# A two-layer hybrid network on one core: state-space products, chunk transposes and chunk states moved between the steps of the second input panel, memory keys' transposes moved into the first

### What does this kernel compute?

```python
def gmlp_mixer(u, v, ws, bs, ln_g):
    vh = layernorm(v.reshape(b, s, GM_HEADS, HEAD_DIM), ln_g.reshape(GM_HEADS, HEAD_DIM))
    vh = vh.reshape(b, nc, GM_CHUNK, GM_HEADS, HEAD_DIM)
    w = jnp.where(causal[None], ws, jnp.zeros_like(ws))
    mixed = jnp.einsum('hts,bcshd->bcthd', w, vh) + bs.T[None, None, :, :, None]
    return u * mixed.reshape(b, s, MIX).astype(u.dtype)

def s5_mixer(u, lam_re, lam_im, b_re, b_im, c_re, c_im, d_skip, log_step, w_glu, b_glu):
    uf = u.astype(f32).reshape(bsz, s, S5_GROUPS, S5_GROUP)
    lam_bar = jnp.exp(lam * step)
    b_bar = ((lam_bar - 1.0) / lam)[..., None] * b_mat
    bu = jnp.einsum('bsgi,gpi->bsgp', uf.astype(jnp.complex64), b_bar)
    _, states = lax.associative_scan(_linear_combine, (a, bu), axis=1)
    y = jnp.einsum('bsgp,gip->bsgi', states, c_mat).real
    y = y + d_skip.astype(f32).reshape(S5_GROUPS, S5_GROUP) * uf
    y = jax.nn.gelu(y.reshape(bsz, s, MIX))
    return (y * jax.nn.sigmoid(y @ w_glu.astype(f32) + b_glu.astype(f32))).astype(u.dtype)

def even_mixer(xn, w_in, w_out, ...):
    z = xn @ w_in
    uv = jax.nn.gelu(z[..., :2 * MIX])
    ya = gmlp_mixer(uv[..., :MIX], uv[..., MIX:], gm_ws, gm_bs, gm_ln_g)
    yb = s5_mixer(z[..., 2 * MIX:], lam_re, lam_im, b_re, b_im, c_re, c_im, d_skip, log_step, w_glu, b_glu)
    return (jnp.concatenate([ya, yb], axis=-1) @ w_out).astype(xn.dtype)
```

### What was edited?

The table products and the chunk transposes and states move between steps 0 to 3 of ev1, the permutation `Vsw` from behind step 1 to behind step 4. The memory keys' transposes go behind step 4 of ev2. In ev0 the permutation back moves from behind step 0 to behind step 2 and the four output banks from behind steps 1 to 4 to behind steps 3 to 6. ScalarE's order of copies follows: the keys' copies go ahead of the weights of ev1, and the weights of ev1 from step 4 on still stand behind the copies of `V`. VectorE builds the scan's factor `rho` ahead of the rotation. PSUM banks are handed out anew. The tables of powers get a buffer of their own (2048 columns), since the memory keys are now written while they are read, and the scratch space of GpSimd's DMA descriptors is set to 8192 bytes.

```diff
--- before.py
+++ after.py
@@ -41,9 +41,10 @@
 def uses_of_banks(layers):
 
     steps = [("kv0", 2), ("kv1", 2), ("rb0", 1), ("kv2", 2), ("kv3", 2), ("bT", 8),
-             ("s5u", 4), ("w", 2), ("memKT", 4), ("uj0", 2), ("uj1", 2), ("uc0", 1), ("uj2", 2),
-             ("uc1", 1), ("uj3", 2), ("uc2", 1), ("uc3", 1), ("V", 4, (0, 1, 2, 3)), ("Vsw", 4, (0, 1, 2, 3)), ("v0", 4, (4, 5, 6, 7)),
-             ("Xp", 4, (4, 5, 6, 7)), ("y", 4, (4, 5, 6, 7)), ("u0", 4, (0, 1, 2, 3)), ("yT", 4), ("mixed", 4), ("glu0", 2), ("yaT", 4), ("glu2", 2), ("out0", 8)]
+             ("s5u", 4), ("memKT", 4, (7, 0, 1, 2)), ("v0", 4, (7, 0, 1, 2)), ("w", 2, (3, 4)), ("uj0", 2, (5, 6)),
+             ("uj1", 2, (3, 4)), ("uc0", 1, (5,)), ("uj2", 2, (6, 3)), ("uc1", 1, (4,)), ("uj3", 2, (5, 6)), ("uc2", 1, (3,)),
+             ("uc3", 1, (6,)), ("V", 4, (4, 3, 5, 6)), ("Vsw", 4, (4, 3, 5, 6)), ("Xp", 4, (7, 0, 1, 2)), ("y", 4, (7, 0, 1, 2)),
+             ("u0", 4, (3, 4, 5, 6)), ("yT", 4), ("mixed", 4), ("glu0", 2), ("yaT", 4), ("glu2", 2), ("out0", 8)]
 
     def attention(l):
         return [(f"xa_norm{l}", 8)] + [(f"{name}{l}", 8, "in turn") for name in ("q", "qT", "sc", "pT", "o", "wo")]
@@ -60,7 +61,7 @@
               ("ycT", 4, O), ("out1", 4, G), ("mo2", 1, O), ("mt3", 3, O), ("mo3", 1, O), ("out1b", 4, O)]
     steps += attention(1) + moe(1)
     first, bank_of, nth_of = {}, [], []
-    used, turn = [0] * 8, {None: 0, G: 0, O: 0}
+    used, turn = [0] * 8, {None: 2, G: 0, O: 0}
     for name, k, *group in steps:
         first[name] = len(bank_of)
         for i in range(k):
@@ -160,6 +161,7 @@
         gate = sb("gate", [P, 2, 4])
         slots = sb("slots", [P, NI], U32)
         idx = sb("idx", [P, 2], U32)
+        powers = sb("powers", [P, 2048])
 
 
         xs = [nc.dram_tensor(f"xs{l}", [T, D], F32).ap() for l in range(2)]
@@ -394,11 +396,10 @@
         dT = sm[0:GI, 96:128]
         B1, B2, BB1, BB2, C1, C2 = [v3(E[4], G, 1024 + 512 * n, 1536 + 512 * n) for n in range(6)]
         xt0 = v3(E[1], KT)
-        diag0, rstd_row0 = hflat[:, 0:512], memKT[:, :, :].rearrange("p a b -> p (a b)")[:, 1280:1792]
+        diag0, rstd_row0 = hflat[:, 0:512], powers[:, 1280:1792]
         xTf = xT[:, :, :].rearrange("p a b -> p (a b)")
         memtok = v3(E[0], 2, 2048, 4096)
         memnT = v3(E[0], 8, 0, 2048)
-        memKTf = memKT[:, :, :].rearrange("p a b -> p (a b)")
         headsel = wsT[0:4, :].rearrange("p (h m) -> p h m", h=4)
 
         xg = [E[1][:, 1024 * n:1024 * n + 1024] for n in range(2)]
@@ -459,7 +460,7 @@
         ropec, ropes = v3(E[3], 4, 2048, 2304), v3(E[3], 4, 2304, 2560)
         dsq, dstd, drec = st[:, 132:164], st[:, 164:196], st[:, 196:228]
         step_, are, th, turn, t8, rho8, Fr, Fi, nr, n1, n2 = [sm[:, 128 + 32 * n:160 + 32 * n] for n in range(11)]
-        mag, Lr, Li, Lt = [v3(memKTf, G, 288 * n, 288 * n + 288) for n in range(4)]
+        mag, Lr, Li, Lt = [v3(powers, G, 288 * n, 288 * n + 288) for n in range(4)]
 
         def t4(lo, k):
             return sm[:, lo:lo + 4 * k].rearrange("p (t k) -> p t k", t=4)
@@ -861,31 +862,30 @@
                                        s5Qn[:, g].rearrange("p j i -> p (j i)"), ident[:])
                 fill(ins, u)
 
-            split_gemm(first["s5u"], "ev2", by_k(xhi), by_k(xlo["ev"]), lambda k: pe.wait_ge(S["xn_ready"], k + 1),
-                       weights_first=True)
-
-            pe.wait_ge(S["s5_tables"], 2)
-            for n in range(2):
-                u = first["w"] + n
-                claim(pe, u)
-                for c in range(4):
-                    for j in range(4):
-                        g = 16 * n + 4 * c + j
-                        ins = pe.matmul(bank(u)[32 * j:32 * j + GI, c * P:(c + 1) * P], BB1[:, g, :], s5PP[:, g, 0:LC, :]
-                                        .rearrange("p k i -> p (k i)"), start=(c == 0), stop=(c == 3),
-                                        skip_group_check=True)
-                fill(ins, u)
-
-            u = first["memKT"]
-            pe.wait_ge(S["even_setup"], 2)
-            for k in range(0, KT, 2):
-                claim(pe, u)
-                for kk in range(2):
-                    for t in range(MT):
-                        ins = pe.transpose(bank(u)[:, kk * NM + t * P:kk * NM + (t + 1) * P],
-                                           memtok[:, t, (k + kk) * P:(k + kk + 1) * P], ident[:])
-                fill(ins, u)
-                u += 1
+            def memory_keys_turned():
+                pe.wait_ge(S["even_setup"], 2)
+                for n in range(4):
+                    u = first["memKT"] + n
+                    claim(pe, u)
+                    for kk in range(2):
+                        for t in range(MT):
+                            ins = pe.transpose(bank(u)[:, kk * NM + t * P:kk * NM + (t + 1) * P],
+                                               memtok[:, t, (2 * n + kk) * P:(2 * n + kk + 1) * P], ident[:])
+                    fill(ins, u)
+
+            def table_products():
+                pe.wait_ge(S["s5_tables"], 2)
+                for n in range(2):
+                    u = first["w"] + n
+                    claim(pe, u)
+                    for c in range(4):
+                        for j in range(4):
+                            g = 16 * n + 4 * c + j
+                            ins = pe.matmul(bank(u)[32 * j:32 * j + GI, c * P:(c + 1) * P], BB1[:, g, :], s5PP[:, g, 0:LC, :]
+                                            .rearrange("p k i -> p (k i)"), start=(c == 0), stop=(c == 3),
+                                            skip_group_check=True)
+                    fill(ins, u)
+
             def chunk_rows(n):
                 taken(pe, first["s5u"] + n)
                 for b in range(2):
@@ -905,13 +905,9 @@
                                        ident[0:NC, 0:NC])
                 fill(ins, u)
 
-            chunk_rows(0)
-            for n in range(1, 4):
-                chunk_rows(n)
-                chunk_columns(n - 1)
-            chunk_columns(3)
-            taken_all(pe, "bT", 8)
-            for n in range(4):
+            def chunk_states(n):
+                if n == 0:
+                    taken_all(pe, "bT", 8)
                 u = first["V"] + n
                 claim(pe, u)
                 taken(pe, first[f"uc{n}"])
@@ -919,6 +915,10 @@
                     ins = pe.matmul(bank(u)[:, g * NC:(g + 1) * NC], s5Q[:, 8 * n + g, :], Uc[:, 8 * n + g, :],
                                     start=(g == 0), stop=(g == 7), skip_group_check=True)
                 fill(ins, u)
+
+            split_gemm(first["s5u"], "ev2", by_k(xhi), by_k(xlo["ev"]), lambda k: pe.wait_ge(S["xn_ready"], k + 1),
+                       weights_first=True, between={4: [(lambda _: memory_keys_turned(), 0)]})
+
             def swapped(n):
                 u = first["Vsw"] + n
                 claim(pe, u)
@@ -947,10 +947,15 @@
                                         start=False, stop=(c == 3), skip_group_check=True)
                 fill(ins, u)
 
-            split_gemm(first["v0"], "ev1", by_k(xhi), by_k(xlo["ev"]), between={1: [(swapped, n) for n in range(4)]})
+            split_gemm(first["v0"], "ev1", by_k(xhi), by_k(xlo["ev"]),
+                       between={0: [(lambda _: table_products(), 0), (chunk_rows, 0)],
+                                1: [(chunk_rows, 1), (chunk_columns, 0)], 2: [(chunk_rows, 2), (chunk_columns, 1)],
+                                3: [(chunk_rows, 3), (chunk_columns, 2)] + [(chunk_states, n) for n in range(3)] +
+                                   [(chunk_columns, 3), (chunk_states, 3)],
+                                4: [(swapped, n) for n in range(4)]})
             split_gemm(first["u0"], "ev0", by_k(xhi), by_k(xlo["ev"]),
-                       between={0: [(swapped_back, n) for n in range(4)], 1: [(chunk_outputs, 0)], 2: [(chunk_outputs, 1)],
-                                3: [(chunk_outputs, 2)], 4: [(chunk_outputs, 3)]})
+                       between={2: [(swapped_back, n) for n in range(4)], 3: [(chunk_outputs, 0)], 4: [(chunk_outputs, 1)],
+                                5: [(chunk_outputs, 2)], 6: [(chunk_outputs, 3)]})
             taken_all(pe, "y", 4)
             for n in range(4):
                 u = first["yT"] + n
@@ -1528,7 +1533,12 @@
                 u = first["bT"] + n
                 await_filled(act, u)
                 evac(act.activation(E[3][:, 512 * n:512 * n + 512], bank(u)[:, :], ACT.Copy), u)
-            weights_between("ev2", "ev1")
+            weights("ev2", RING, KT)
+            for n in range(4):
+                u = first["memKT"] + n
+                await_filled(act, u)
+                evac(act.activation(memKT[:, 2 * n:2 * n + 2, :].rearrange("p a b -> p (a b)"), bank(u)[:, :], ACT.Copy), u)
+            weights("ev1", 0, RING)
             for n in range(2):
                 u = first["w"] + n
                 await_filled(act, u)
@@ -1536,11 +1546,6 @@
```

(15 more changed lines are left out.)

### What did one profiled run look like?

The page is one execution under the profiler, slowest core; times in us unless marked ns, Lnnn a source line. Parts: engine busy times, 40 slices in busy tenths (PEclk is TensorE's granted clock), DMA queues, the critical chain, the costliest instruction groups (busy, mean ns, idle before and its releaser), DMA issues.

```text
span 1174.9 us, 15456 instructions
## 1 busy us (share of the span) xinstructions
PE 1141.5 (97%) x5270; PEld 857.1 (73%) x5270; DVE 699.6 (60%) x1255; ACT 610.4 (52%) x1185; POOL 376.0 (32%) x343
## 2 busy tenths in 40 slices
PE   9998999999999899999999999989999998999998
PEld 5467875788778567777878887778887786677776
DVE  5896444322332788888644992672223318888886
ACT  2553156355633377777625364453465423777773
POOL 1033440564222021112536664253342130211114
PEclk9998899999999999999999999999999999999999
DMA  9524031378101999997722130011311008999968
GB/s 375 216 109 104 10 117 72 110 277 329 72 1 36 367 405 393 385 392 263 168 89 78 72 130 14 1 72 73 143 72 72 1 1 349 396 399 394 385 236 187
DMA packets 35411, 216.35 MB, mean 184 GB/s; under 512 B 9499, under 2 KB 9627, under 8 KB 23296
## 3 DMA queue, kind: packets, MB, share of 16 engines
q1 hardware_dynamic: 23024, 181.02, 39.8%
q0 software_dynamic: 9888, 27.17, 8.0%
q10 hardware_dynamic: 2432, 7.29, 1.6%
HBM read 191.31 MB, written 32.51 MB: 191 GB/s over the span
## 4 chain that ended last, share of the span: by engine, by line
PE 81%; DVE 9%; DMA 5%; ACT 3%; issue 1%; SPq 0%; DVEq 0%; POOL 0%; POOLq 0%; ACTq 0%
PE bank L814 39%; PE bank L1191 8%; PE bank L1162 8%; PE bank L1157 6%; DMA E<-in_xt 2%; PE bank L1015 2%; PE bank L1037 2%; DMA E<-xs,idx 2%; PE bank L1214 2%; PE bank L787 1%; PE bank L976 1%; PE bank L919 1%; DVE E2r L2405 1%; DVE E L2063 1%; DVE E L2061 1%
## 5 line engine op out<-in xcount | busy, mean ns | idle before, releaser
L643 POOL TENSOR_TENSOR wlo<-W,whi 128x512 fp32r<-128x512 f32 x176 | 256.4, 1467 | 426.5 <-ACT whi L1421 424.7
L1421 ACT ACTIVATE whi<-W 128x512 fp32r<-128x512 f32 x176 | 108.5, 631 | 240.5 <-PE bank L814 236.5
L814 PE MATMUL bank<-whi,xTr 128*128 128x512 f32 x480 | 193.8, 404 | 0.9 <-ACT E L1911 0.6
L814 PE MATMUL bank<-wlo,xTr 128*128 128x512 f32 x416 | 163.1, 392 | 0.0
L814 PEld LDWEIGHTS bank<-whi,xTr 128*128 128x128 f32 x480 | 91.0, 190 | 21.9 <-POOL wlo L643 1.7
L814 PE MATMUL bank<-whi,E4r 128*128 128x512 f32 x256 | 99.7, 390 | 0.0
L1162 PE MATMUL bank<-E4r,E1r 128*128 128x512 f32 x360 | 98.8, 423 | 0.0
L814 PEld LDWEIGHTS bank<-wlo,xTr 128*128 128x128 f32 x416 | 78.9, 190 | 16.7 <-issue 1.2
L2013 DVE TENSOR_TENSOR h<-bank,h 128x512 f32<-128x512 f32 x32 | 21.8, 692 | 115.0 <-PE bank L814 115.0
L1162 PEld LDWEIGHTS bank<-E4r,E1r 128*128 128x128 f32 x360 | 67.6, 188 | 26.9 <-issue 13.4
L1191 PE MATMUL bank<-whi,E2r 128*128 128x512 f32 x240 | 83.0, 407 | 2.3 <-DVE E2r L2405 0.6
(11 more groups left out here) (488 smaller groups left out, 2453.0 us busy)
## 6 DMA issues: line engine op xcount, KB each, us to landing
W<-in_panels SPq DMA_DIRECT2D x25, 2048.0 KB, 8.5
W<-in_up SPq DMA_DIRECT2D x16, 2048.0 KB, 14.1
E<-in_up SPq DMA_DIRECT2D x16, 2048.0 KB, 14.9
E<-in_down SPq DMA_DIRECT2D x16, 1024.0 KB, 15.3
xT<-in_down SPq DMA_DIRECT2D x16, 1024.0 KB, 16.2
ybuf<-E SPq DMA_DIRECT2D x26, 512.0 KB, 10.2
ybuf<-memV POOLq DMA_DIRECT2D x12, 1024.0 KB, 22.5
h<-in_x SPq DMA_DIRECT2D x8, 512.0 KB, 12.9
```

The costliest lines, as they stand in the source:

```text
L643: pool.tensor_tensor(wlo[s_ % RING][:, :], slot(name)[:, block_of(name, k), :], whi[s_ % RING][:, :].bitcast(F32), ALU.subtract).then_inc( ...
L814: ins = pe.matmul(bank(u + t)[:, :], a, b, start=(k == 0 and n == 0), stop=(k == KT - 1 and n == 2))
L1421: act.activation(whi[s_ % RING][:, :], slot(name)[:, block_of(name, k), :], ACT.Copy).then_inc(S["w_hi"], 1)
```

### What were the times without the change?

| | |
|---|---|
| median of 3 runs | 1170.39 us (1168.61 to 1176.48) |
| the profiled execution | 1176.74 us, span 1174.9 us |
| PE, DVE, ACT, POOL busy | 97%, 60%, 52%, 32% |
| ev2's first and last matmul start | 73.9 and 95.5 us |
| ev1's first matmul | 122.4 us |
| ev0's last matmul start | 183.9 us |
| high and low part of one step's weights, ScalarE and GpSimd, near 128 us | 0.63 and 1.28 us |
| PE busy, 96 to 100, 100 to 104, 104 to 108, 108 to 112 us | 2.76, 3.08, 3.61, 3.48 of 4 us |
| granted clock, 96 to 108, 108 to 112, 112 to 124, 124 to 128 us | 1.00, 0.80, 0.50, 0.56 |
| granted clock, 186 to 188, 188 to 190, 190 to 192, 192 to 194 us | 1.00, 0.73, 0.50, 0.91 |

### What did the forecast say?

TensorE was taken to bound the kernel badly from ev2's end to ev1's start; of 12 us recoverable, two waits take most, leaving some 2 us less possible half-clock cost: 1169 us, range 1161 to 1178.

### Faster or slower?

The edit cost 0.56% of the run time.

| | kernel before | changed kernel |
|---|---|---|
| first comparison, 20 runs each | 1171.22 us median (1165.06 to 1177.65) | 1178.68 us median (1174.87 to 1182.06) |
| second comparison, another occasion, 35 and 12 runs | 1173.8 us median (1165.02 to 1179.59) | 1178.07 us median (1174.15 to 1178.97) |
| ratio, first comparison | | 1.0056, 95% interval 1.0038 to 1.0075 |
| ratio, second comparison | | 1.0023, 95% interval 1.0004 to 1.0042 |

The ratios are worked out over the single runs and are not quotients of the medians, which would be 1.0064 and 1.0036. The change makes the kernel slower by some 0.2 to 0.6%. The profiled execution of the changed kernel took 1177.91 us, span 1176.0 us; that of the kernel before 1176.74 us, which is 5.5 us above its own median. So the two traces differ by about 1 us where the medians differ by 4 to 7.5.

The account below looks back on a forecast made before the run.

Parts of the forecast that it names:

- the same 2 us: Gated product: start near 186 against 188.1, a gain of some 2 us, less what half clock may cost behind either wait.
- the half clock in step 4 of the second panel: Step 4 behind the wait for its weights: possible half clock, subtracted from the gain without a size.
- Up to 12 us of gaps and half clock could be given back: End of ev2 to start of ev1: 6.5 us on the states, 2.4 on ev1's start, some 3 of gaps.
- The 11 us given for the small work: End of ev2 to start of ev1: TensorE does about 11 us of small work in 26.5 us.
- The eight table DMAs end near 124.3 us and step 4 starts near 128.5: Copies of V wait for table DMAs, starting near 124.3; step 4's weights stand behind them, so it starts near 128.5.
- A step takes 2.7 us: Panel steps at full clock: twelve matmuls take 2.7 us, from 84 in 19.05 us.
- the 174: Last output bank: twelve steps and the inserted work from step 4 bring it to about 174, before 175.8.
- A fixed chain of 12.2 us leads from the last output bank to the product, and the wait grows to about 7 us: Squares, root, normalising and gain take about 12.2 us; two steps fewer cover them, so 1.6 us of wait grows.
- The product starts near 186 us, a gain of 2: Gated product: starts near 186 against 188.1, some 2 us gained, less what half clock may cost behind either wait.
- The way to slower, half clock through the states and step 4, 1177 us: Clock falls during states, stays low through step 4: costs 6 to 9 us; slower by over 1% had chance 0.11.

### Why was the prediction wrong?

The prediction was 1169 us, 1161 to 1178, from a trace of the kernel before that showed half clock in its chunk states, and it said that the change would start the gated product 2 us earlier. Measured were 1178.68 us against 1171.22 (ratio 1.0056, 1.0038 to 1.0075), and 1178.07 against 1173.8 on another occasion.

Two steps failed. The gain was read off an execution with half clock and taken off a median in which executions without it have their part. Taken off 1174.8 us, the median of 25 executions with half clock, the same 2 us would have given about 1173 and not 1169. And the half clock in step 4 of the second panel, which was named but put at nothing in the sum, took 1.8 and 2.3 us in two traces; with a start of that step 0.5 and 2.7 us later than reckoned it used up the 2 us.

**The main cause.** The time here is set by a path and not by TensorE's work: chunk states, permutation, scan, outputs, layer norm of v, gated product. The change shortened what stands ahead of the path and put work into it. From step 4 of the second panel to the last output bank the kernel before takes 36.7 us and the changed one 47.0 and 47.5: two panel steps more (5.4 us), the permutation behind step 4 instead of ahead of it (3.4 us), and half clock in step 4 (1.8 and 2.3 us). This uses up the 8 to 10 us by which step 4 starts earlier. TensorE came to the end of the third panel 3 to 6 us earlier (181.4 and 178.7 us in two traces, 184.3 before) and then waited 7.0 us instead of 1.6 for the norm; the product started at 190.7 and 188.0 us, against 188.1 before. With the norm left out of both kernels the changed one, slower by 4 to 7.5 us until then, took 1169.4 us against 1170.8 over all runs, and against 1172.4 over the runs of the other kernel that had the half clock. With the late places of the outputs alone, in the kernel before, the product started 5.3 us later and the kernel took 1181.0 us against 1173.8.

**The second cause, which the prediction missed altogether.** The kernel before does not always run as in the trace that was read. In 10 of 35 runs, and 7 of 23 on another occasion, its mean clock was 0.995 or more and it took 1165 to 1171 us; in the others the clock was 0.993 or less and it took 1171 to 1180 us. A trace of one of the first kind (1167.0 us) shows the chunk states in 7.3 us instead of 13.0 and the gated product at 180.2 us instead of 188.1. The changed kernel never had such a clock in 32 runs (0.988 to 0.993); part of that is half clock while TensorE waits for the norm. So against the executions with half clock it is slower by about 3 us (1178.1 against a median of 1174.8 for 25 of them), and against the others by some 10 us; the medians mix the two.

Step by step:

- *Up to 12 us of gaps and half clock could be given back.* The gaps did close: PE was busy for 15.00 of the 15 us from 95 to 110, 11.85 before. But 8.9 of those 12 us, 6.5 on the states and 2.4 on the second panel's start, were lost only in the executions that had the half clock; the one without it did both in 8.1 us less (5.7 and 2.3). The baseline was the profiled execution, 1176.7 us, while the gain was taken off the median of 1170.4. This step failed: it took for the kernel's rule what is one of its two modes. The 11 us given for the small work are too few as well: at full clock TensorE was busy with it for 17.8 us, from 97.2 to 117.1. The sum did not use this number.
- *The eight table DMAs end near 124.3 us and step 4 starts near 128.5.* Measured 124.9 and 129.0 us in one trace. In the other step 4 began at 131.15: the chunk states began 1.1 us later there, and the last sixteen of them, whose copy stands ahead of step 4's weights, took 3.5 us at half clock against 2.3. The wait was right, its size short by 0.5 to 2.7 us.
- *A step takes 2.7 us.* Step 4 took 5.0 and 4.5 us. The half clock was named as a way to slower and left out of the sum. This mis-sized term, with the one above, puts the last output bank at 178.6 and 176.0 us instead of 174. With the wait ahead of step 4 taken away it still took 4.3 us, so the half clock does not come from that wait. (Eleven steps stand between, not twelve; the 174 comes out with eleven.)
- *A fixed chain of 12.2 us leads from the last output bank to the product, and the wait grows to about 7 us.* Right: 12.0 us in both traces from ScalarE's start on that bank, where the rows of the kernel before give 11.95 to the end of the gain, and a wait of 7.0.
- *The product starts near 186 us, a gain of 2.* It started at 190.7 and 188.0 us. Besides, it then took 5.1 and 6.5 us, with half clock behind the long wait (granted clock 0.50 from 188 to 192 us), 5.4 before. That the change had no gain to give follows from these terms.
- *The way to slower, half clock through the states and step 4, 1177 us.* This is nearest to what happened, yet the first 48 of the 64 chunk states kept full clock in each trace of the changed kernel.

The Trainium skill, page "TensorE: Matmul & The Clock Gate", section "What's actually happening", says that the monitor's window runs free of the kernel, so that the moment of a clock change varies from run to run. By that rule one program could fall on either side of a fall in the clock, and the traces agree in this much: the kernel before had 1.00 and 0.50 over the same stretch, from 112 to 120 us, behind the same work. That the window's phase is what decides between them is not shown; no run here sets the phase.

The Trainium skill, page "Perfetto Trace Analysis", section "Optimization Strategy", says that interleaving regimes with different bottlenecks may improve performance. Here it did not (ratio 1.0056), because one regime was a path of dependent steps that the inserted work made longer.

What stays open: with the weights of steps 4 to 7 made ahead of the copies the kernel took 1176.5 us, and with the outputs at their early places 1176.9; both differences from 1178.1 lie within the intervals. Of the 3 us against the half-clock executions, the first output panel's start shows 0.9 to 2.3 us (210.0 and 211.25 against 208.9 to 209.1). The rest is within the scatter of what follows: from that start to the end of the span the traces take 964.3 to 966.0 us in three half-clock executions of the kernel before, 964.8 and 965.6 in the changed kernel, and 964.1 to 968.1 over all eleven traces of this case. The side changes (the scan's factor built ahead, the own buffer of the power tables, the memory keys moved, the banks, the scratch space) were not tried alone; with the terms above closing to 0.3 us from step 4 to the last output bank, the traces leave them little there. Why the clock falls in some executions and not in others is not shown. That the changed kernel can never keep its clock is not shown either, only that it did not in 32 runs.

### What carries over to other kernels?

Before work is moved between the steps of a large product to fill its gaps, follow the path that the moved work belongs to up to the next point where TensorE must wait, and count the steps that then stand inside the path, and the steps left behind it: here two steps of 2.7 us more ahead of the last output, and two fewer behind it, turned a wait of 1.6 us into 7.0. Look at the mean clock of each timed run of the kernel before, not of the traced one alone, before a stretch of half clock is booked as a gain: one trace at 1176.7 us stood for a kernel whose median was 1171.2. Weights of the next step can go ahead of copies that wait for a DMA or for small matmuls: this took away the wait of 2.7 us at step 4 and started the product 1.9 us earlier, though the kernel's time moved by no more than its noise (1176.5 against 1178.1 us).

### What did the runs show of the hardware that was not expected?

- TensorE can stand at half clock while it is busy without a gap: 4.00 of 4 us from 112 to 116 at a granted clock of 0.50, in matmuls of 64 columns, behind 12 us of small matmuls and transposes in which no wait was longer than 1.3 us. The same matmuls ran at 1.00 in another execution of the same program, behind the same transposes: 64 of them took 7.3 us there and 13.0 here.
- The two modes of the kernel before are about 8 us apart (product at 180.2 and at 188.1 us), though its instructions are the same, so that a single trace of it can be 5 us away from its median.
- Half clock that comes during a wait is paid only by what runs behind it, and how much is not fixed by the length of the wait: the gated product took 3.6 us behind no wait, 5.1 to 6.6 behind 6 to 7 us, and behind 1.6 us it took 5.4 in four traces and 3.7 in a fifth, where the clock stayed at 1.00.
